# A fused transformer block on eight cores: the order of the transfer queue where the mixer ends and the feed-forward part begins

### Which function is being tuned?

```
x = x + rmsnorm(merged @ w_out, norm_post_mix)

h2 = rmsnorm(x, norm_pre_ffn)
gate, up = split(h2 @ w_ffn_in)          # 1024 -> 2 x 2816
y = (silu(gate) * up) @ w_ffn_out        # 2816 -> 1024
x = x + rmsnorm(y, norm_post_ffn)
```

### What was edited?

Three edits. `EARLY`, the number of pieces issued before the mixer's last stores, goes from 12 to 8, so that the last store stands right behind the store before it. In `sp_ffn`, the identity, the gains and the rows of blocks 4 and 5 are issued before piece 8 (the ninth), and pieces 8 to 17 behind them; the first tile's two residual blocks go behind the rows of block 6. In the first tile only, the square, the scaling and the transposes of the next tile's blocks stand at later jb (`SQ_0`, `H2_0`, `TP_0`).

```
-        EARLY = 12
+        EARLY = 8
...
-                        for i in range(8):
+                        for i in range(EARLY):
                             load_w(e, i)
                     if s >= NP + 2:
                         store(2 * s - 4)
                     if s + 3 < NT + 2:
                         load_x(2 * s + 7)
-                    if s == NT + 1:
-                        for i in range(8, EARLY):
-                            load_w(e, i)
                     if s >= NP + 2:
                         store(2 * s - 3)
...
-        W_AT = [18, 20, 23, NPC]
+        SQ_0 = [5, 9, 13, 17]
+        H2_0 = [6, 10, 14, 18]
+        TP_0 = [8, 12, 16, 20]
+        W_AT = [EARLY, 18, 23, NPC]
+
+        def place(ti, late, usual):
+            return late if ti == 0 else usual
...
                 mixer_done(e)
-                for i in range(EARLY, 18):
-                    load_w(e, i)
                 e.dma_start(out=idb2[:], in_=idb_d).then_inc(const2_in, 16)
...
-                    load_r(g0)
-                    load_r(g0 + 1)
+                    if ti:
+                        load_r(g0)
+                        load_r(g0 + 1)
                     if ti + 1 < NT2:
                         for c in range(NS):
                             load_h(g0 + NS + c)
+                            if ti == 0 and c == 2:
+                                load_r(0)
+                                load_r(1)
                             if ti == 0 and c:
                                 for i in range(W_AT[c - 1], W_AT[c]):
                                     load_w(e, i)
...
-                        if jb in TP_AT and ti + 1 < NT2:
-                            head((ti + 1) * NS + TP_AT.index(jb))
+                        if jb in place(ti, TP_0, TP_AT) and ti + 1 < NT2:
+                            head((ti + 1) * NS + place(ti, TP_0, TP_AT).index(jb))
```

More of the change, by code:

```diff
@@ L1921, in act_ffn @@
                         if ti + 1 < NT2:
[L1922 to L1925, removed]
+                            if jb in place(ti, SQ_0, SQ_AT):
+                                square((ti + 1) * NS + place(ti, SQ_0, SQ_AT).index(jb))
+                            if jb in place(ti, TP_0, TP_AT):
+                                evict_h((ti + 1) * NS + place(ti, TP_0, TP_AT).index(jb))
                     for c in range(NS):
@@ L1956, in dve_ffn @@
                         e.tensor_tensor(out=actT[:, jb, :], in0=sg[jb % 2][:], in1=RING[u % NR], op=ALU.mult).then_inc(rfree[u % NR], 1)
-                        if jb in H2_AT and ti + 1 < NT2:
-                            head((ti + 1) * NS + H2_AT.index(jb))
+                        if jb in place(ti, H2_0, H2_AT) and ti + 1 < NT2:
+                            head((ti + 1) * NS + place(ti, H2_0, H2_AT).index(jb))
                     for c in range(NS):
```

### What does the profiler show before the change?

The page is one execution under the profiler, slowest core; times in us unless marked ns, Lnnn a source line. Parts: engine busy times, 40 slices in busy tenths (PEclk is TensorE's granted clock), DMA queues, the critical chain, the costliest instruction groups (busy, mean ns, idle before and its releaser), DMA issues.

```text
span 2155.2 us, 44446 instructions; the slowest of 8 cores (2150.4 to 2155.2 us)
## 1 busy us (share of the span) xinstructions
PE 1977.1 (92%) x13505; PEld 1141.6 (53%) x13505; DVE 1004.9 (47%) x2552; ACT 837.5 (39%) x1906; POOL 889.5 (41%) x1278
## 2 busy tenths in 40 slices
PE   2777858999999999999999499999999999999998
PEld 1444535666666666666667244444444444444443
DVE  3777756777777777777763021212122221212111
ACT  3677644555555555555543121212222222212111
POOL 2777676666666666666564102021111102020202
PEclk7788879999999999999999799999999999999999
DMA  7555342444444444430221941111120203030201
GB/s 205 157 157 156 110 122 61 91 91 89 85 90 91 91 90 88 86 92 2 92 80 49 262 150 59 59 49 69 40 79 20 98 1 108 11 108 10 79 1 59
DMA packets 102149, 185.23 MB, mean 86 GB/s; under 512 B 8864, under 2 KB 59424, under 8 KB 101792
## 3 DMA queue, kind: packets, MB, share of 16 engines
q1 hardware_dynamic: 76048, 165.09, 24.4%
q0 software_dynamic: 25872, 17.30, 6.8%
HBM read 166.11 MB, written 50.86 MB: 101 GB/s over the span
## 4 chain that ended last, share of the span: by engine, by line
PE 77%; DVE 8%; issue 5%; POOL 3%; ACT 2%; SPq 2%; DMA 2%; DVEq 1%; POOLq 0%; ACTq 0%
PE PS L333 28%; PE PS L1849 27%; PE PS L1892 14%; DVE cacc L1177 2%; SPq L164 1%; POOL nsc L1549 1%; PE PS L469 1%; PE PS L346 1%; DVE cacc L1175 1%; ACT hT L836 1%; PE PS L491 1%; POOL T2g L1555 1%; PE PS L500 1%; DMA mergedT<-w_in 1%; PE PS L1861 1%
## 5 line engine op out<-in xcount | busy, mean ns | idle before, releaser
L333 PE MATMUL PS<-hT,arena 128*128 128x256 bf16 (+1 forms) x2816 | 343.2, 276 | 0.6 <-DVE arena L1073 0.5
L1956 DVE TENSOR_TENSOR f_actT<-f_sg,PS 128x512 bf16<-128x512 bf16 x176 | 120.7, 687 | 473.0 <-PE PS L1849 395.9
L333 PE MATMUL PS<-arena,hT 128*128 128x512 bf16 (+2 forms) x1536 | 311.3, 348 | 7.3 <-ACT hT L836 4.6
L1849 PE MATMUL PS<-hT,arena 128*128 128x512 bf16 x1408 | 308.5, 378 | 0.0
L1849 PE MATMUL PS<-f_h2T,arena 128*128 128x512 bf16 x1408 | 306.5, 379 | 0.0
L1892 PE MATMUL PS<-arena,f_actT 128*128 128x512 bf16 x1408 | 305.2, 379 | 0.0
L333 PEld LDWEIGHTS PS<-hT,arena 128*128 128x128 bf16 x2816 | 272.1, 99 | 55.7 <-issue 14.6
L1920 ACT ACTIVATE f_sg<-PS 128x512 bf16<-128x512 f32 x176 | 104.0, 596 | 351.1 <-PE PS L1849 350.1
L1892 PEld LDWEIGHTS PS<-arena,f_actT 128*128 128x128 bf16 x1408 | 137.8, 98 | 166.1
L1849 PEld LDWEIGHTS PS<-f_h2T,arena 128*128 128x128 bf16 x1408 | 137.3, 98 | 163.3
L1849 PEld LDWEIGHTS PS<-hT,arena 128*128 128x128 bf16 x1408 | 134.6, 96 | 166.2 <-issue 1.8
(11 more groups left out here) (170 smaller groups left out, 2880.3 us busy)
## 6 DMA issues: line engine op xcount, KB each, us to landing
arena<-w_bf SPq DMA_DIRECT2D x33, 512.0 KB, 7.9
xb<-xp SPq DMA_DIRECT2D x32, 512.0 KB, 3.9
xb<-xm SPq DMA_DIRECT2D x32, 512.0 KB, 4.5
xr<-xm SPq DMA_DIRECT2D x32, 512.0 KB, 6.8
out<-xr SPq DMA_DIRECT2D x32, 512.0 KB, 5.5
f_xr<-out SPq DMA_DIRECT2D x32, 512.0 KB, 4.2
out<-f_xr SPq DMA_DIRECT2D x32, 512.0 KB, 2.7
f_xh<-out SPq DMA_DIRECT2D x28, 512.0 KB, 5.2
```

Source lines behind the costliest of these rows:

```text
L333: ins = e.matmul(out_ap, lhsT=l, rhs=r, start=(i == 0), stop=(i == n - 1))
L1849: ins = e.matmul(RING[u % NR], lhsT=l, rhs=r, start=(i == 0), stop=(i == n - 1))
L1956: e.tensor_tensor(out=actT[:, jb, :], in0=sg[jb % 2][:], in1=RING[u % NR], op=ALU.mult).then_inc(rfree[u % NR], 1)
```

### How fast was the old version?

| | |
|---|---|
| median of 3 runs | 2156.06 us (2155.22 to 2156.12) |
| the profiled execution, its own time | 2156.78 us |
| its span on the slowest core (core 1) | 2155.2 us |
| spans of the other cores | 2150.4 to 2154.4 us |
| TensorE busy | 1977.1 us, 92% |
| VectorE, ScalarE, GpSimd busy | 1004.9, 837.5, 889.5 us |
| moved by all transfers | 185.23 MB |

### What was predicted before the run?

TensorE was taken to bound the feed-forward stage, with one idle wait: 29.94 us plus 1.76 of low clock, less 0.5 for piece 9. Core 5 then being slowest, 31.0 us off 2156.06 gives 2125 us, range 2121.5 to 2131.

### What happened to the run time?

Change in run time: -1.4%.

Over four runs each, the changed kernel has a median of 2125.56 us (2124.9 to 2126.77) against 2155.64 us (2154.96 to 2156.12) before. The ratio is 0.9861, with a 95% interval of 0.9844 to 0.9878: 30.1 us faster, where 31.0 us faster, 2125 us, was forecast.

A forecast was written before the change was run, and what follows sets the result against it.

The forecast's parts named there:

- The wait and where it comes from: TensorE's 29.94 us wait at the first tile's transposes comes from rows f_xh queued late, and goes entirely.
- The clock term: Work right behind the stall ran at the lower granted clock; without the stall 0.40 + 1.36 = 1.76 us go.
- The store's early issue: First stage's last store goes ahead of pieces 8 to 11: issued at 1197.8 instead of 1203.99 us, landed at 1204.5.
- The rows' landing: Block 4 lands at 1213.5 instead of 1237.1 us; h2 follows 5 us later, 2.8 us ahead of need.
- Piece 9 at jb 8: First tile, weight pieces 8 and 9 land at 1217.3 and 1219.2 us, needed at 1217.8 and 1219.5; 0.5 us taken.
- The stream's end: Last weight piece, 32, lands at 1266.9 us, 5.4 us before the down projection needs it at 1272.3.
- The slowest core: Core 5 becomes slowest at 2124.2 us, with core 1 left at 2124.0 us.
- B: Rival: new waits of 2 to 6 us, for pieces 8 and 9 or the last ones; 2127 to 2131 us, chance 0.14.
- C: Rival: memory holds the rows, landing no sooner than 1237.1 us; only later jb count, 10.4 us, 2145.7 us; chance 0.03.
- D: Rival: weight stream ends too late, making it slower; at 160 GB/s a loss of 10.6 us, 2166.7 us; chance 0.03.

The follow-up runs named there:

- the store alone: Kernel before with only EARLY 12 to 8: last store ahead of pieces 8 to 11, constants and rows still behind piece 17; 2156.4 us, ratio 1.0003.
- the table of doses: Seven runs, the kernel before and the changed one included: MB behind the drained queue up to block 4 against its landing, 1.6 to 7.9 MB, 8.2 to 32.3 us.
- the heads alone: Changed kernel with the transfer queue in the order of before, square, head and transposes kept at jb 5, 6, 8; 2145.5 us, ratio 0.9952.
- residual blocks first: Changed kernel with the first tile's two residual blocks ahead of block 4 again, 1.05 MB more; 2128.0 us, ratio 0.9872.
- four pieces ahead of the store: Changed kernel with pieces 8 to 11 ahead of the last store again; 2129.87 us, ratio 0.9877.
- two pieces ahead: Changed kernel with pieces 8 and 9 between the last store and the constants; 2126.06 us, ratio 0.9861.
- four pieces behind the store: Changed kernel with pieces 8 to 11 behind the last store and ahead of the constants; 2130.94 us, ratio 0.9885.
- queue only: Changed kernel with its new queue order, but square, head and transposes at jb 2, 3, 5 as before; 2133.3 us, ratio 0.9894.

### Why the prediction held, and which of its terms were off

**The wait and where it comes from.** This step held. The full 29.94 us went on core 1, whose way from the start of the second stage to the end went from 2155.2 - 1190.21 = 965.0 to 2123.3 - 1190.06 = 933.2 us:

```profile
1190.06 31.24 PE L1854 MATMUL PS<-hT,arena 128*128 128x512 bf16 x144
1221.14 0.61 PE L1866 MATMUL PS<-f_idb,f_h 128*128 128x128 bf16 x8
```

That is 31.8 us, against 29.94 + 1.76 = 31.7 in the sum. The clock term is part of it: the transposes take 0.61 us, and 64 matmuls 13.98 us, the rate of full clock.

**The store's early issue.** The step gave it as the first of three things moved. It took 6.7 us from issue to landing and put the end of the drain at 1204.5 us; on core 1 the store took 5.7 us and the drain ended at 1203.5. As an edit of its own it brings nothing, as the run with the store alone shows. It helps only because the constants and the rows, and not the pieces, follow it. With four pieces in either place the time is 4 to 6 us over the changed kernel. SyncE of core 1, the drain's end and the rows, and ScalarE's square:

```profile
1203.46 0.34 SPq L1772 DMA_DIRECT2D f_idb<-idb  x1
...
1204.33 0.90 SPq L1778 DMA_DIRECT2D f_xh<-out  x2
...
1212.25 1.06 ACT L1908 ACTIVATE f_h<-f_xh 128x1024 bf16<-128x1024 f32 x1 [2.34 <-DMA f_xh<-out]
```

**The rows' landing.** Forecast 1213.5 us on core 1. They were issued at 1204.33 us and landed 7.8 us later, at 1212.1: of the 1.4 us that they came early, 1.0 is the earlier end of the drain. From the start of the square h2 took 4.1 us there and 3.7 on core 7, where I counted 5: I had added a silu and a product for jb 6, but one of each stood in the 3.7 us of the earlier trace rows already. The margin was 4.7 us instead of 2.8. That both misses fell on the safe side is luck.

**Piece 9 at jb 8.** This term was mis-sized: 0.5 us forecast and 0.0 in the profile. In four profiled runs with this queue up to piece 9, three of 32 cores waited at jb 8, 0.2, 0.7 and 1.1 us. On core 1 piece 8 was issued at 1205.3 us and landed 10.1 us later, at 1215.4 instead of 1217.3 us; 1.0 of these 1.9 us is again the drain. For the rest, the stretch right behind the drain ran at 319 GB/s, not at 278:

```profile
1206.00:1210.00 4.00, 4.00 (x20) 1.81 (x19) 0.69 (x1) 1.05 (x2) 0.00 (x0) 1.00 0.94 319
1210.00:1215.00 5.00, 5.00 (x25) 2.22 (x24) 1.18 (x2) 1.63 (x3) 0.74 (x2) 1.00 1.05 319
...
1206.00:1248.00 42.00, 42.00 (x208) 19.15 (x207) 11.84 (x15) 12.18 (x20) 2.22 (x6) 1.00 1.00 281
```

These first bytes are the gains and the rows, in long runs of 4 and 8 KB; the pieces of `w_ffn_in`, in runs of 512 bytes, follow. That the length of the runs makes the rate fits the table of doses but was not tested by itself. That the place was the thin one was right: it is where 1.05 MB more makes a wait.

**The stream's end.** Forecast for piece 32: 1266.9 us, 5.4 us before its need. On core 7, where the second stage starts 1.8 us later, 1268.5 us and 5.6 us. The mean of the stream up to block 7 was 281 GB/s on core 1 for the 278 assumed. The pieces landed 10 to 12 us after their issue but at a rate of one in 1.9 us (0.52 MB at 281 GB/s), so whatever part of a transfer's time is fixed lay under other transfers. The fit in the Trainium skill, DMA: Bandwidth & Descriptors, "Anatomy of one DMA", is for one transfer issued by GpSimd. The estimate in the prediction that added its 2.0 us to each transfer of this queue put the last landing 43 us later than the forecast, which this trace, with 1268.5 us, does not bear out.

**The slowest core.** Forecast: core 5 with 2124.2 us. It was core 7 with 2125.2, since its second stage began at 1192.04 us and not at 1189.38 as before. From there to the end every core took 933.1 to 933.4 us, so the first stage's own scatter decides which core is last. The forecast took each core's start as it was and left this scatter out; in the other three executions cores 2, 2 and 6 were last, with 2123.4 to 2124.1 us. That the median came out within 0.6 us of the forecast is in part luck: a late start here, and a wait for piece 9 that was counted and did not come.

**The rivals.** B (new waits of 2 to 6 us) did not occur, but each of its mechanisms was met once something was put ahead of the rows: h2 late with four pieces, a piece late with the residual blocks. C is refuted: the rows landed at 1212.1 us on core 1, not 1237.1. Its price, 10.4 us for the late places alone, was what the run with the heads alone gave, 10.6. D had no sign of it.

### What carries over to other kernels?

In the queue of these runs the landing of a transfer followed the bytes ahead of it, counted from when the queue last ran empty: 1.6 to 7.9 MB took 8 to 32 us. Count them to the one that is waited for; moving the store among the same bytes brought nothing here, though the chain of waits shows a long row there. When something needed early stands in a stream, put it first, and move the need behind the landing with the margin measured on all cores: here the order alone brought 23 us, the later need alone 10.6, and both together 30.

### What did the runs show of the hardware that was not expected?

A short wait of TensorE can cost more than itself. The granted clock behind the wait of 3.73 us above (the stretches of that core):

```profile
1216.00:1222.00 6.00, 4.29 (x20) 1.72 (x18) 0.01 (x1) 1.81 (x4) 0.35 (x2) 1.00 0.95 285
1222.00:1226.00 4.00, 1.98 (x11) 1.29 (x12) 3.07 (x4) 1.77 (x3) 0.38 (x1) 0.62 0.88 248
1226.00:1230.00 4.00, 4.00 (x11) 1.46 (x10) 0.00 (x0) 1.61 (x4) 0.00 (x0) 0.53 1.05 276
```

From 1.00 (2.4 GHz) it goes to means of 0.62 and 0.53, that is, mostly 1.2 GHz, the last of them with TensorE busy all the time. What the transposes and the matmuls behind the wait took over 0.61 and 13.98 (64), 17.43 (80) or, in the run with the residual blocks first, 3.62 us (16):

| wait, us | run, core | lost behind it, us |
|---|---|---|
| 0.88 | four pieces ahead of the store, 0 | 0 |
| 1.45 | two pieces ahead, 5 | 0 |
| 1.88 | residual blocks first, 4 | 0 |
| 1.98 | residual blocks first, 3 | 1.7 |
| 2.44 | four pieces ahead of the store, 5 | 0.18 + 1.54 = 1.7 |
| 3.59 | four pieces behind the store, 4 | 0.40 + 0.90 = 1.3 |
| 3.73 | four pieces ahead of the store, 1 | 0.40 + 2.45 = 2.9 |
| 4.25 | queue only, 3 | 0.40 + 2.20 = 2.6 |
| 6.15 | four pieces behind the store, 5 | 0.40 + 1.26 = 1.7 |
| 19.20 | heads only, 2 | 0.40 + 1.56 = 2.0 |
| 29.94 | before, 1 | 0.40 + 1.36 = 1.8 |

On all cores of these runs the waits of up to 1.9 us at this place cost nothing behind them, and those of 2.4 us and more cost 1.3 to 3.0 us, without growing with the length. For the waits of 2.4 to 4.3 us that is a quarter to a half of what they cost in all. A stall made short, but not short enough, keeps this price.
